# Weight blocks of a two-layer decoder: 512 columns of gate or value, and half-height down blocks for two outputs

## What was changed

The up weights of a layer were 11 blocks of 256 gate and 256 value columns, each cast by two DMAs. They become 12 blocks, gate and value in turn: ten of 512 columns and two of 256, each cast by one DMA. The down weights were 8 blocks of all 22 row blocks for one output chunk (128 columns). They are 8 blocks still, now of 11 row blocks for two output chunks (256 columns), and TensorE takes the two outputs side by side, half by half. The bytes are the same; the plan has 285 loads, where it had 275.

```diff
     for l in range(2):
-        for b in range(11):
-            B["U%d_%d" % (l, b)] = ("w_up", l, 8, [(0, 256 * b, 256), (256, DFF + 256 * b, 256)])
-        for o in range(8):
-            B["D%d_%d" % (l, o)] = ("w_down", l, 22, [(0, 128 * o, 128)])
+        for b in range(6):
+            for gv in range(2):
+                B["U%d_%d%s" % (l, b, "gv"[gv])] = ("w_up", l, 0, 8, gv * DFF + 512 * b, 512 if b < 5 else 256)
+        for o in range(4):
+            for part in range(2):
+                B["D%d_%d%s" % (l, o, "ab"[part])] = ("w_down", l, 11 * part, 11, 256 * o, 256)
...
-        for n, (d0, s0, n_) in enumerate(parts):
-            src = N.dram[tn][l, :, s0:s0 + n_].rearrange("(k p) c -> p k c", p=128)
-            dst = N.wsc[bi, :, 0:kc * ncols].rearrange("p (k c) -> p k c", k=kc)[:, :, d0:d0 + n_]
-            pool.e.dma_start(out=dst, in_=src).then_inc(*sig.up((j, n), 16))
+        src = N.dram[tn][l, k0 * 128:(k0 + kc) * 128, c0:c0 + ncols].rearrange("(k p) c -> p k c", p=128)
+        dst = N.wsc[N.bidx[FIRST_USE[j]], :, 0:kc * ncols].rearrange("p (k c) -> p k c", k=kc)
+        pool.e.dma_start(out=dst, in_=src).then_inc(*sig.up(j, 16))
...
 def pe_down(N, pe, place, o, js):
...
     if js[0] == 0:
-        pe_wait_w(N, pe, i)
         N.down[o], freed = N.claim(key)
         pe_wait_bank(pe, N, freed)
     for j in js:
+        i = WNUM[place, "D%d_%d%s" % (l, o // 2, "ab"[j // 11])]
+        pe_wait_w(N, pe, i)
         pe.wait_ge(N["dve_ffn"], ("act", kind, g, l, j))
-        mm = pe.e.matmul(N.down[o][:, 0:T], lhsT=w[:, j, :], rhs=B.act[:, j, :], start=(j == 0), stop=(j == 21))
+        mm = pe.e.matmul(N.down[o][:, 0:T], lhsT=wview(N, i)[:, j % 11, o % 2 * 128:o % 2 * 128 + 128], rhs=B.act[:, j, :], start=(j == 0), stop=(j == 21))
     if js[-1] == 21:
         mm.then_inc(*N["pe_ffn"].up(key))
-        N.wfree[i] = ("pe_ffn", key)
+    elif js[-1] == 10:
+        mm.then_inc(*N["pe_ffn"].up(("half",) + key))
+    if o % 2 and js[-1] in (10, 21):
+        N.wfree[i] = ("pe_ffn", key if js[-1] == 21 else ("half",) + key)

 def pe_ffn(N, pe, kind, g, l):
...
-        for jj in range(2):
+        blocks = [WNUM[place, "U%d_%d%s" % (l, b // 2, gv)] for gv in "gv"]
+        for j in (2 * b, 2 * b + 1):
             for gv in range(2):
-                key = ("up", kind, g, l, 2 * b + jj, gv)
-                pe_proj(N, pe, place, "pe_ffn", key, w, gv * 256 + jj * 128, 128, T)
+                key = ("up", kind, g, l, j, gv)
+                pe_wait_w(N, pe, blocks[gv])
+                pe_proj(N, pe, place, "pe_ffn", key, wview(N, blocks[gv]), j % 4 * 128, 128, T)
...
-        N.wfree[i] = ("pe_ffn", key)
+                N.wfree[blocks[gv]] = ("pe_ffn", key)
...
-    pe_down(N, pe, place, 0, range(21))
-    pe_down(N, pe, place, 1, range(21))
-    pe_down(N, pe, place, 0, range(21, 22))
-    pe_down(N, pe, place, 1, range(21, 22))
+    for js in (range(11), range(11, 21), range(21, 22)):
+        for o in range(2):
+            pe_down(N, pe, place, o, js)
...
-    for o in range(2, 8):
-        pe_down(N, pe, place, o, range(22))
-        pe_sum_y(N, pe, place, o - 2)
+    for o in range(2, 8, 2):
+        for js in (range(11), range(11, 22)):
+            for oo in (o, o + 1):
+                pe_down(N, pe, place, oo, js)
+                if js[-1] == 21:
+                    pe_sum_y(N, pe, place, oo - 2)
```

More of the change, by code:

```diff
@@ L27, in weight_blocks @@
     for n, c0, nc_ in ev:
-        B[n] = ("w_in_even", 0, 8, [(0, c0, nc_)])
-    B["EO0"] = ("w_out_even", 0, 8, [(0, 0, 512)])
-    B["EO1"] = ("w_out_even", 0, 8, [(0, 512, 512)])
+        B[n] = ("w_in_even", 0, 0, 8, c0, nc_)
+    B["EO0"] = ("w_out_even", 0, 0, 8, 0, 512)
+    B["EO1"] = ("w_out_even", 0, 0, 8, 512, 512)
     od = [("O0", 0, 512), ("O1", 512, 256), ("O2", 768, 512), ("O3", 1280, 256), ("O4", 1536, 512), ("O5", 2048, 256),
@@ L33, in weight_blocks @@
     for n, c0, nc_ in od:
-        B[n] = ("w_in_odd", 0, 8, [(0, c0, nc_)])
-    B["OO0"] = ("w_out_odd", 0, 4, [(0, 0, 512)])
-    B["OO1"] = ("w_out_odd", 0, 4, [(0, 512, 512)])
+        B[n] = ("w_in_odd", 0, 0, 8, c0, nc_)
+    B["OO0"] = ("w_out_odd", 0, 0, 4, 0, 512)
+    B["OO1"] = ("w_out_odd", 0, 0, 4, 512, 512)
     for l in range(2):
-        for b in range(11):
-            B["U%d_%d" % (l, b)] = ("w_up", l, 8, [(0, 256 * b, 256), (256, DFF + 256 * b, 256)])
-        for o in range(8):
-            B["D%d_%d" % (l, o)] = ("w_down", l, 22, [(0, 128 * o, 128)])
+        for b in range(6):
[4 more added lines that the diff above has]
+                B["D%d_%d%s" % (l, o, "ab"[part])] = ("w_down", l, 11 * part, 11, 256 * o, 256)
     return B
@@ L55, in stage_wplan @@
         return ["O0", "O1", "O2", "O4", "O3", "O5", "O6", "OO0", "OO1"]
-    return ["U%d_%d" % (l, b) for b in range(11)] + ["D%d_%d" % (l, o) for o in range(8)]
+    return (["U%d_%d%s" % (l, b, gv) for b in range(6) for gv in "gv"]
+            + ["D%d_%d%s" % (l, o, part) for o in range(4) for part in "ab"])
 WPLAN = [(place, n) for place in STAGES for n in stage_wplan(place[2], place[3])]
@@ L386, in wview @@
 def wview(N, i):
-    _, _, kc, parts = N.blocks[N.plan[i]]
-    ncols = sum(p[2] for p in parts)
+    _, _, _, kc, _, ncols = N.blocks[N.plan[i]]
     return N.wslots[i % NSLOT][:, 0:kc * ncols].rearrange("p (k c) -> p k c", k=kc)
@@ L409, in pool_cast_ahead @@
         N.cast_next += 1
-        tn, l, kc, parts = N.blocks[FIRST_USE[j]]
-        bi = N.bidx[FIRST_USE[j]]
-        ncols = sum(p[2] for p in parts)
+        tn, l, k0, kc, c0, ncols = N.blocks[FIRST_USE[j]]
         sig = N.cast[j % NCAST]
         if j >= NCAST:
-            pool.wait_ge(sig, (j - NCAST, len(N.blocks[FIRST_USE[j - NCAST]][3]) - 1))
-        for n, (d0, s0, n_) in enumerate(parts):
-            src = N.dram[tn][l, :, s0:s0 + n_].rearrange("(k p) c -> p k c", p=128)
-            dst = N.wsc[bi, :, 0:kc * ncols].rearrange("p (k c) -> p k c", k=kc)[:, :, d0:d0 + n_]
-            pool.e.dma_start(out=dst, in_=src).then_inc(*sig.up((j, n), 16))
+            pool.wait_ge(sig, j - NCAST)
+        src = N.dram[tn][l, k0 * 128:(k0 + kc) * 128, c0:c0 + ncols].rearrange("(k p) c -> p k c", p=128)
+        dst = N.wsc[N.bidx[FIRST_USE[j]], :, 0:kc * ncols].rearrange("p (k c) -> p k c", k=kc)
+        pool.e.dma_start(out=dst, in_=src).then_inc(*sig.up(j, 16))
 COPY_PIECES = ([("s_kv128", "c128", 128, i, 0, 120) for i in range(16)]
@@ L440, in sp_load_w @@
         first = FIRST_USE.index(N.plan[j])
-        _, _, kc, parts = N.blocks[N.plan[j]]
-        n = kc * sum(p[2] for p in parts)
-        sp.wait_ge(N.cast[first % NCAST], (first, len(parts) - 1))
+        _, _, _, kc, _, ncols = N.blocks[N.plan[j]]
+        n = kc * ncols
+        sp.wait_ge(N.cast[first % NCAST], first)
         if j >= NSLOT:
@@ L1524, in sp_ffn @@
     B, dr = N.ff[kind], N.dram
-    for b in range(11):
-        sp_load_w(N, sp, WNUM[place, "U%d_%d" % (l, b)])
-        if kind == "S" and b == 0:
+    for n in stage_wplan("ffn", l):
+        sp_load_w(N, sp, WNUM[place, n])
+        if kind == "S" and n == "U%d_0g" % l:
             wait_border(N, sp, place)
             sp.e.dma_start(out=B.stg[:], in_=dr["sffn"][l].rearrange("i r c -> (i r) c")).then_inc(*N["ld_sffn"].up(l, 16))
-    for o in range(8):
-        sp_load_w(N, sp, WNUM[place, "D%d_%d" % (l, o)])
-        if kind == "S" and o == 1:
+        if kind == "S" and n == "D%d_1a" % l:
             sp.wait_ge(N["dve_ffn"], ("ost", l, 40))
@@ L1546, in pool_ffn @@
     for b in range(11):
-        pool_cast_ahead(N, pool, WNUM[place, "U%d_%d" % (l, b)])
+        pool_cast_ahead(N, pool, WNUM[place, "U%d_%d%s" % (l, b // 2, "gv"[b % 2])])
         for j in (2 * b, 2 * b + 1):
@@ L1572, in pool_ffn @@
         pool_io(N, pool, place, b)
-    for o in range(8):
-        pool_cast_ahead(N, pool, WNUM[place, "D%d_%d" % (l, o)])
+    for n in stage_wplan("ffn", l)[12:]:
+        pool_cast_ahead(N, pool, WNUM[place, n])
 def pe_down(N, pe, place, o, js):
     kind, g, _, l = place
-    B, i, T = N.ff[kind], WNUM[place, "D%d_%d" % (l, o)], tokens(place)
-    w, key = wview(N, i), ("y",) + place + (o,)
+    B, T, key = N.ff[kind], tokens(place), ("y",) + place + (o,)
     if js[0] == 0:
-        pe_wait_w(N, pe, i)
         N.down[o], freed = N.claim(key)
@@ L1596, in pe_ffn @@
     for b in range(11):
-        i = WNUM[place, "U%d_%d" % (l, b)]
-        w = wview(N, i)
-        pe_wait_w(N, pe, i)
-        for jj in range(2):
+        blocks = [WNUM[place, "U%d_%d%s" % (l, b // 2, gv)] for gv in "gv"]
+        for j in (2 * b, 2 * b + 1):
             for gv in range(2):
-                key = ("up", kind, g, l, 2 * b + jj, gv)
-                pe_proj(N, pe, place, "pe_ffn", key, w, gv * 256 + jj * 128, 128, T)
-                if (b, jj, gv) == (0, 0, 0):
+                key = ("up", kind, g, l, j, gv)
+                pe_wait_w(N, pe, blocks[gv])
```

(4 more changed lines are left out.)

## The computation

```python
D_MODEL, D_FF, FFN_CONV, SEQ, DEC_SEQ = 1024, 2816, 3, 2048, 8

def conv_ffn(h, buf, w_up, dw_w, dw_b, w_down):
    up = h @ w_up                                   # (L, 1024) @ (1024, 5632)
    c, buf_new = causal_dwconv(up, buf, dw_w, dw_b) # 3 taps over positions
    g, val = jnp.split(c, 2, axis=-1)
    return (jax.nn.gelu(g) * val) @ w_down, buf_new # (L, 2816) @ (2816, 1024)

def trunk(x, ...):
    for layer in range(DEPTH):                      # DEPTH = 2
        h = rmsnorm(x, p['norm_pre_mix'][layer])
        ...                                         # y: the mixer
        x = x + rmsnorm(y, p['norm_post_mix'][layer])
        h = rmsnorm(x, p['norm_pre_ffn'][layer])
        f, fb = conv_ffn(h, ffn_buf[layer], p['w_up'][layer], ...)
        x = x + rmsnorm(f, p['norm_post_ffn'][layer])
```

## Where the time went without the edit

| | |
|---|---|
| time, median of 2 runs | 3470.72 us (3468.04 to 3473.4) |
| the profiled execution, its own time | 3465.01 us |
| span of the slowest core in it | 3463.4 us |
| TensorE matmul busy | 2082.3 us, 60% |
| VectorE busy | 1705.7 us, 49% |
| ScalarE busy | 1324.4 us, 38% |
| GpSimd busy | 387.9 us, 11% |
| DMA queue of the casts (software): packets, MB, share of 16 engines | 112624, 66.62, 15.7% |
| DMA queue of the loads (hardware): packets, MB, share | 132121, 405.68, 49.6% |
| chain of waits: DMA `wslot<-wsc` | 7% |
| chain of waits: TensorE L1587 (down product) | 6% |

### Its profile

One profiled execution on the slowest core, in us unless ns is written; L12 is line 12 of the kernel. 1 busy time (PEld: TensorE's weight loads), 2 busy tenths in 40 slices (PEclk: granted clock), 3 DMA queues, 4 the chain that ended last, 5 costly groups with the idle time before them and its releaser, 6 DMA issues.

```text
span 3463.4 us, 41702 instructions; the slowest of 8 cores (3409.5 to 3463.4 us)
## 1 busy us (share of the span) xinstructions
PE 2082.3 (60%) x12701; PEld 1127.8 (33%) x12701; DVE 1705.7 (49%) x2925; ACT 1324.4 (38%) x2657; POOL 387.9 (11%) x710
## 2 busy tenths in 40 slices
PE   1043548878665888936433599527575455599806
PEld 1012213333333434312212244225343354544305
DVE  0029485746243758494735768233434322285505
ACT  0022425736243657424231566223333311175504
POOL 2100000412000212000000022010000011121102
PEclk7565768989876899957655699767685766699957
DMA  9767212999995775513995456798240655455495
GB/s 138 96 93 106 73 47 70 167 198 189 192 140 110 169 208 190 180 75 64 59 10 186 129 180 221 99 133 234 86 136 14 210 197 204 188 188 173 107 49 179
DMA packets 244961, 474.96 MB, mean 137 GB/s; under 512 B 114953, under 2 KB 185675, under 8 KB 218609
## 3 DMA queue, kind: packets, MB, share of 16 engines
q1 hardware_dynamic: 132121, 405.68, 49.6%
q0 software_dynamic: 112624, 66.62, 15.7%
HBM read 501.51 MB, written 156.33 MB: 190 GB/s over the span
## 4 chain that ended last, share of the span: by engine, by line
PE 25%; DVE 21%; DMA 18%; issue 15%; SPq 10%; another core or an unknown queue 5%; ACT 4%; DVEq 1%; POOL 0%; ACTq 0%; POOLq 0%
DMA wslot<-wsc 7%; PE ps L1587 6%; DVE ffn_P_c0t L1702 6%; PE ps L1019 6%; DMA od_S_cst<-c 5%; SPq L1540 3%; DVE ffn_P_act L1711 3%; SPq L1079 3%; PE ps L1037 2%; PE ps L2004 2%; DVE ev_P_cc L1389 2%; SPq L447 2%; DMA p_kv<-od_P_kvs 2%; DVE od_P_pT L2163 1%
## 5 line engine op out<-in xcount | busy, mean ns | idle before, releaser
L1019 PE MATMUL ps<-hT,wslot 128*128 128x512 bf16 (+1 forms) x4760 | 928.4, 358 | 127.9 <-DMA wslot<-wsc 71.4
L1019 PEld LDWEIGHTS ps<-hT,wslot 128*128 128x128 bf16 x4760 | 447.3, 102 | 596.9 <-issue 166.2
L1587 PE MATMUL ps<-ffn_P_act,wslot 128*128 128x512 bf16 x1408 | 339.5, 398 | 92.9 <-DVE ffn_P_act L1711 67.5
L1389 DVE SCALAR_TENSOR_TENSOR ev_P_cc<-ev_P_ub,cbp,ev_P_cc 128x512 f32<-128x512 f32 x480 | 325.9, 743 | 0.8 <-issue 0.3
L974 DVE TENSOR_TENSOR yT_P<-yT_P,rstd_post 128x512 f32<-128x512 f32 x128 | 86.3, 684 | 460.0 <-ACT rstd_post L924 460.0
L1662 ACT ACTIVATE ffn_P_c0t<-ps,ffnp 128x512 f32<-128x512 f32 x352 | 277.5, 788 | 89.5 <-DVE ffn_P_act L1711 89.5
L1705 DVE SCALAR_TENSOR_TENSOR ffn_P_c0t<-ffn_P_up,ffnp,ffn_P_c0t 128x512 f32<-128x512 f32 x352 | 264.3, 751 | 37.0 <-DVE ffn_P_c0t L1702 0.5
L1702 DVE SCALAR_TENSOR_TENSOR ffn_P_c0t<-ffn_P_up,ffnp,ffn_P_c0t 128x512 f32<-128x512 f32 x352 | 262.3, 745 | 27.9 <-POOL ffn_P_up L1558 23.2
L938 DVE SCALAR_TENSOR_TENSOR hT<-xT,gains,rstd_pre 128x512 bf16<-128x512 f32 x128 | 86.2, 746 | 318.5 <-ACT rstd_pre L924 318.5
L1587 PEld LDWEIGHTS ps<-ffn_P_act,wslot 128*128 128x128 bf16 x1408 | 142.1, 101 | 282.8 <-issue 134.4
L1659 ACT COPY ffn_P_up<-ps 128x512 f32<-128x512 f32 x352 | 206.8, 588 | 8.3 <-PE ps L1019 8.3
(11 more groups left out here) (312 smaller groups left out, 2901.9 us busy)
## 6 DMA issues: line engine op xcount, KB each, us to landing
wslot<-wsc SPq DMA_DIRECT2D x165, 1024.0 KB, 8.8
s_kv<-c SPq DMA_DIRECT2D x128, 510.0 KB, 8.4
wslot<-wsc SPq DMA_DIRECT2D x80, 704.0 KB, 7.3
od_S_cst<-c SPq DMA_DIRECT2D x16, 2048.0 KB, 11.3
wsc<-w_up POOLq DMA_DIRECT2D x44, 512.0 KB, 141.0
od_S_cst<-c SPq DMA_DIRECT2D x16, 1024.0 KB, 6.3
s_kv<-c SPq DMA_DIRECT2D x32, 504.0 KB, 16.6
wslot<-wsc SPq DMA_DIRECT2D x25, 512.0 KB, 10.4
```

Source lines behind the costliest of these rows:

```text
L1019: mm = pe.e.matmul(ps[0:M, 0:T], lhsT=w[:, k, col0:col0 + M], rhs=N.hT[:, k, 0:T], start=(k == 0), stop=(k == 7))
L1389: ins = dve.e.scalar_tensor_tensor(out=cc, in0=uj, scalar=N.cbp[:, c, j:j + 1], in1=cc, op0=ALU.mult, op1=ALU.add)
L1587: mm = pe.e.matmul(N.down[o][:, 0:T], lhsT=w[:, j, :], rhs=B.act[:, j, :], start=(j == 0), stop=(j == 21))
```

## Forecast, written ahead of the run

It took prompt tiles behind casts at the start, late halo copies in the first feed-forwards, and activation waits in the down product to decide. 25 + 12 + 20 + 8 - 10 = 55 us off 3470.7: about 3416 us, range 3355 to 3472.

## Measured

Faster: a run takes 1.3% less time than it did.

The change took the kernel from 3466.86 us to 3422.42 us, a ratio of 0.9873 (95% interval 0.9838 to 0.9908): 44 us faster, 1.3%. Medians here take in every execution, while the ratios leave out those in which one half of the chip ran over 1% longer at a lower granted clock, so a ratio can differ a little from the quotient of two medians. The profiled execution of after took 3404.65 us.

What follows compares the result with a forecast made beforehand.

Steps and rivals of the forecast that it cites:

- the order of the outputs: Down product: side by side, eleven of 21 matmuls of output 1 fit in TensorE's wait; 2.6 us in each of eight prompt stages, 20 us.
- Longer cast pieces in the down blocks: Down casts in pieces twice as long take some load off a full DMA queue, about 8 us gained.
- The start: TensorE's 170.3 us wait for prompt tiles behind weight casts: part issue, part bytes; tiles land 25 us earlier.
- the rate: At the start, the 8.4 MB of up blocks go at about 110 GB/s instead of 83.
- GpSimd's late halo copies: First feed-forward stages: half as many cast DMAs remove TensorE's 21.05 us stand, counted as 12 us because DMA engines are saturated.
- its way to the slow side: Start gains nothing; paired slots cost saturated prompt stages 2 us a pair, 11 pairs or more in a few stages; about 3480 us.
- Sample stages: Paired up blocks leave less prefetch depth: 5 us lost in each of the two sample stages, which wait for weights anyway.

## Looking back

### Why the time came out near the forecast, though the sum was made of wrong parts

The forecast was 3416 us, 55 us gained; it was 44 us. That the two are near each other is in part luck. The gain from the order of the outputs came as forecast, and a loss in the sample stages came with about the size forecast. Of the three other gains one was half as large, one turned into a loss and one was not seen, and a gain from the layout of the down blocks, which was not foreseen, made up for part of that.

**Main cause.** The down product. With its blocks and its order changed alone, the kernel took 3409.59 us for 3456.02 (ratio 0.986) on one chip and 3394.63 for 3420.93 (0.991) on another; the whole change has 0.987, 3422.42 us for 3466.86. It has two parts:

- *Order, 16 to 23 us (ratios 0.9952 and 0.9934 alone).* TensorE waits about 3 us for each of the last activations, because VectorE makes one in 3.6 us. Done one output after the other, 24 matmuls are still to do when the wait is over; side by side it is 13, since outputs 0 and 1 have both used activations 0 to 10 by then. In feed-forward 0 of P2 these matmuls took 7.1 us before and 4.9 us with the order alone (mean of the cores; the granted clock was 0.73 and 0.58 of full speed there, so eleven matmuls fewer saved 2.2 us and not 3.2). The prompt feed-forwards of P0 and P2 got 2.1 to 2.9 us shorter, those of P1 not at all (in feed-forward 1 of P1 TensorE never waits in the down product), and those of P3 5.2 and 2.5 us; together that is 17 us. The prediction said 2.6 us in each of eight stages, 20 us: the mechanism held, and the sum nearly, though not in each stage.
- *Layout, 14 to 26 us more (ratios 0.991 for 0.9952 and 0.9859 for 0.9934).* A block of 11 row blocks for two outputs is done with after 22 matmuls, and its slot goes to the next load while TensorE still waits for activations. The longest gap between two weight loads there was 24.7 us before, 21.8 with the order alone and 17.0 with the down blocks (feed-forward 0 of P0, mean of the cores). It pays where TensorE waits for down weights: in feed-forward 0 of P0, P1 and P3 these waits were 15.2 us together with the order alone and 4.0 with the down blocks, and the three stages got 9.9 us shorter. In feed-forward 0 of P2, where TensorE never waits for a weight, the gap fell as well, from 15.8 to 11.1 us, and the stage took 123.4 us for 123.8. The rest of this part isn't traced to a stage with certainty. With the side-by-side order on all outputs but the old blocks the ratio was 0.998 and these waits were 19.9 us, so the order of the other outputs doesn't give this gain; the blocks are needed. The prediction had seen only that the down casts get longer pieces. That the size of this part differs by almost half between two chips, and that the intervals overlap on one, leaves it less firm than the order.

**Longer cast pieces in the down blocks, forecast 8 us: nothing that can be seen.** With the pieces cut back to 256 B and all else kept, the ratio was 0.991, as with 512 B (3393.72 and 3394.63 us; the intervals reach 0.003 to either side, some 10 us, so a gain of a few us could hide in them), though the casts took 43.0% of the DMA engines' time instead of 37.6% in the stretch where they run. That stretch (240 to 340 us) lies in the first mixer, where the chain of waits of before (240 to 400 us) gives weight loads 4.1%, prompt tile loads 2.9% and nothing to the casts; engine time saved there is hardly on the path. The Trainium skill ("DMA: Bandwidth & Descriptors", Specifications) asks for transfers of at least 512 B for line rate and puts a read-modify-write below that. The trace agrees that small pieces cost engine time, by a seventh here (43.0 to 37.6), and no gain of it was seen at the kernel's end.

**The start, forecast 25 us: about 10 us.** TensorE waits 170 us there for prompt tiles that stand behind the weight casts on GpSimd's queue. The prediction took it that GpSimd's stall while issuing casts was part of this wait, and that the casts would speed up from 83 to 110 GB/s. The stall went (third tile issued at 38.7 us for 157.8 on the slowest core) and the tile landed 178 us after its issue, behind the casts in the same queue. The casts got no faster: between 100 and 150 us they ran at 96 GB/s for 94 in the mean of the cores, and the first 16 MB were written by 174 us in both kernels. So the rate is the step that failed, and 119 us of earlier issue brought the data little: on eight cores' mean the tile is there at 202.5 us for 213.4, and with the casts in two DMAs again at 214.9. The first stage got 9.4 us shorter than before, and is 11.5 us shorter than with the casts in two. What makes up these 10 us, fewer DMAs or longer pieces, stays open. The Trainium skill ("Perfetto Trace Analysis", DMA Instruction — SWDGE (GPSIMD)) says that the profiler's end of such an instruction is when the descriptors are written, not when the data have moved; this trace agrees, with 0.56 us shown for a load that landed 178 us later.

**GpSimd's late halo copies, forecast 12 us: a loss of 10 us in their place.** The 21 us for which TensorE stood in the first feed-forward of P1 went as foreseen, but its waits for up and projection weights rose from 5.2 to 24.5 us over this stage and the next (slowest core). The three stages from that feed-forward to mixer 1 of P1 took 438.8 us for 429.0. With the casts in two DMAs they took 439.2, with the up blocks alone 433.4, with the down blocks alone 428.7. So the loss, 4 to 10 us, hangs on the up blocks. The likeliest reason is read from the code and was not tried by itself: gate and value blocks are used and freed together, and with four slots only the next pair can be in flight where three blocks could. A smaller rival was not tried either: with 285 loads for 275 one more load and one more cache copy fall into these stages. The prediction named the shallower prefetch as its way to the slow side and in its sum charged it to the sample stages only.

**Sample stages, forecast 5 us lost in each: 7 to 10 us more of waiting.** TensorE's waits before up matmuls there rose from 25.5 to 35.1 and from 16.0 to 23.3 us (mean of the cores). Every kernel with the new up blocks has 34 to 35 and 23 to 25 us there, every one without them 21 to 26 and 11 to 17. The whole stages don't show it so plainly: the first took 172.5 us for 164.9, the second 138.7 for 149.1.

All in all the up blocks gained about 10 us at the start and lost about as much later: on top of the down blocks they bring nothing that can be seen (0.9873 for the change, 0.9859 for the down blocks alone, the intervals overlap and it may not be the same chip). What they are worth without the down blocks is open: alone they gave 0.9932 (0.9894 to 0.997), but up to the end of mixer 0 of P2 the stages sum to 1603.2 us for 1604.7.

### What to carry to other kernels

When an accumulation waits for its last inputs, run two outputs side by side so that little is left once they come, and cut the weight blocks along the same halves, so that a slot is free while the wait lasts; the second pays only in stages that wait for weights. A stall at issue is not a late transfer: look when the data land, and what stands ahead of them in the queue. With four slots, two blocks that are used and freed together leave two in flight where there were three; count that against what fewer and longer DMAs save.

### What the runs showed that was not expected

Cores go in pairs. Cores 0 and 1, 2 and 3, and so on stand 20 to 30 us apart when the last prompt group comes, and in each pair one core is slow in its feed-forward and the other slow in the stage after. Stage lengths of before by core, from the same instruction as above:

```
core                        0    1    2    3    4    5    6    7
feed-forward 0 of P3      156  131  161  131  131  163  162  131
feed-forward 0 of S       152  174  150  178  178  151  155  181
```

At the end of its feed-forward 0 of P3 each core stores the halo columns of its prompt, element by element. The core behind is still in its down product then, and on core 2 the chain of waits has 33.9 us for one weight load at 2193 us. That the neighbour's stores cause it was not tried. In after the slow core of a pair loses less (139 to 146 us for 156 to 163).

Three chips gave 3456.02, 3417.69 and 3420.93 us for the kernel before, a range of 1.1%, nearly as large as the effect studied. Only ratios on one chip could be compared.

GpSimd issued 17 DMAs in its first 17 us without a stall, in both kernels, and was held at the next (12.4 us before, 10.8 us after). Before, eight more casts followed up to 157 us, most of them held 12 to 14 us each and the last 42.0 us.
